# Router product with the router weights stationary in two 64-column groups, and the tokens moving

### Which function is being tuned?

```python
def hier_moe(h, w_rg, b_rg, w_re, b_re, w_eg, w_eu, w_ed):
    t = h.reshape(-1, D)
    lg = (t @ w_rg).astype(jnp.float32) + b_rg          # 4 groups
    p_g = jax.nn.softmax(lg, axis=-1)
    g_idx = jnp.argmax(lg, axis=-1)
    g_w = jnp.take_along_axis(p_g, g_idx[:, None], axis=1)
    le = jnp.einsum('nd,gde->nge', t, w_re) + b_re      # 4 groups x 8 experts
    le = jnp.take_along_axis(le, g_idx[:, None, None], axis=1)[:, 0]
    top_v, top_i = lax.top_k(le, TOP_K)
    gate = g_w * jax.nn.softmax(top_v, axis=-1)
    expert = g_idx[:, None] * EXPERTS_PER_GROUP + top_i
    y = routed_experts(t, expert, w_eg, w_eu, w_ed)
    return jnp.einsum('nk,nkd->nd', gate, y)

def trunk_layer(...):
...
    x = x + jnp.concatenate([a_out, b_out], axis=-1) @ w_out
    x = x + memory_attend(rms_norm(x, g_xattn), mem_k, mem_v, w_xq, w_xo)
    x = x + hier_moe(rms_norm(x, g_ffn), w_rg, b_rg, w_re, b_re, w_eg, w_eu, w_ed)
```

### What does the change do?

Each eighth of the contraction now has 64 columns of the router weights stationary (its own 36 and 28 of what follows, which are multiplied and ignored), and h3T moving with 128 columns. Even eighths accumulate in PSUM partitions 0 to 63, odd ones in 64 to 127. ScalarE copies the result to SBUF (`lgT`, in the place of `pcol`), and one product with `sel` (two stacked 36-column identities) adds the two halves and turns them to tokens by 36. In TensorE's order the first part stands before the residual products of the next tile, the last product between their two halves.

```diff
-        wr = sb("router_w", [P, KD, NG + NE])
+        wr_row = sb("router_w", [P, KD * (NG + NE) + HALF - NG - NE])
+        wr = wr_row[:, 0:KD * (NG + NE)].rearrange("p (k n) -> p k n", k=KD)
...
+            lgT = pcol[:].rearrange("p c n -> p (c n)")[:, 0:P]
+            sel = sb("r_sel", [P, NG + NE])
...
                     def h3T_out(i):          # ScalarE; the same in VectorE's
...
-                        need(act, S["r_psum"], i)
+                        need(act, S["lgT_psum"], i)
...
+                    def lgT_out(i):          # ScalarE
+                        act.wait_ge(S["lgT_psum"], i + 1)
+                        need(act, S["r_psum"], i)
+                        act.activation(lgT, psr[:, P:2 * P], ACT.Copy).then_inc(S["lgT_done"], 1)
                     for s in range(NT):
                         if 1 <= s < NT:
                             square1(s)
+                        if 0 <= s - 2 < NT:
+                            lgT_out(s - 2)
                         if 1 <= s < NT:
                             exps(s)
...
                 def _(dve):
+                    dve.tensor_tensor(sel[:], ident[:, 0:NG + NE], ident[:, HALF:HALF + NG + NE], ALU.add).then_inc(S["sel_done"], 1)
...
-                    def logits(i):
+                    def logits_turned(i):
                         if i < NT - 2:
                             pe.wait_ge(S["h3T_done"], i + 1)
                         else:
                             pe.wait_ge(S["h3T_last"], i - (NT - 3))
+                        need(pe, S["lgT_done"], i)
+                        for j in range(KD // LANES):
+                            for g in range(LANES):
+                                k = LANES * j + g
+                                last = pe.matmul(psr[HALF * g:HALF * g + HALF, P:2 * P], wr_row[:, (NG + NE) * k:(NG + NE) * k + HALF], h3T[:, k, :], start=(j == 0), stop=(j == KD // LANES - 1))
+                        last.then_inc(S["lgT_psum"], 1)
+
+                    def logits(i):
+                        pe.wait_ge(S["lgT_done"], i + 1)
+                        if i == 0:
+                            pe.wait_ge(S["sel_done"], 1)
                         need(pe, S["lg_done"], 2 * i)
-                        for k in range(KD):
-                            last = pe.matmul(psr[:, 0:NG + NE], h3T[:, k, :], wr[:, k, :], start=(k == 0), stop=(k == KD - 1))
-                        last.then_inc(S["r_psum"], 1)
+                        pe.matmul(psr[:, 0:NG + NE], lgT, sel[:], start=True, stop=True).then_inc(S["r_psum"], 1)
...
                             ranks(s - 3)
+                        if 0 <= s - 2 < NT:
+                            logits_turned(s - 2)
                         if 0 <= s - 1 < NT:
                             residual(s - 1, 0)
-                            residual(s - 1, 1)
                         if 0 <= s - 2 < NT:
                             logits(s - 2)
+                        if 0 <= s - 1 < NT:
+                            residual(s - 1, 1)
                     turn_p(NT - 1)
                     residual(NT - 1, 0)
                     ranks(NT - 3)
                     turn_h3(NT - 2)
                     residual(NT - 1, 1)
+                    logits_turned(NT - 2)
+                    gate_early(range(0, 2))
                     logits(NT - 2)
-                    gate_early(range(0, 5))
+                    gate_early(range(2, 5))
                     turn_h3(NT - 1)
                     ranks(NT - 2)
                     gate_early(range(5, 7))
+                    logits_turned(NT - 1)
+                    gate_early(range(7, KD))
                     logits(NT - 1)
-                    gate_early(range(7, KD))
```

More of the change, by code:

```diff
@@ L456, in _ @@
                     pool.memset(total[:], 0.0).then_inc(S["ident_set"], 1)
-                    pool.wait_ge(S["ident_set"], 4)
+                    pool.memset(wr_row[:, KD * (NG + NE):], 0.0).then_inc(S["ident_set"], 1)
+                    pool.wait_ge(S["ident_set"], 5)
                     pool.affine_select(out=ident[:], in_=ident[:], compare_op=ALU.not_equal, fill=1.0, base=0,
@@ L1467, in build @@
             zb = h3
-            small = wr[:].rearrange("p k n -> p (k n)")
+            small = wr_row
             fss = small[:, 0:6].rearrange("p (t a) -> p t a", a=2)
@@ L1482, in build @@
             names = ("consts iotas squares1 eps1 rstd1 h2T_done s_psum max_done nb_done exp_done rc_done prob_done "
-                     "p_turned pT_done pT_last h3T_last prob_out o_psum x2_done squares eps rstd h3_done turned h3T_done r_psum lg_done gmax gidx gif gexp "
+                     "p_turned pT_done pT_last h3T_last prob_out o_psum x2_done squares eps rstd h3_done turned h3T_done sel_done lgT_psum lgT_done r_psum lg_done gmax gidx gif gexp "
                      "goh lsel le8 v8 i8 i2f ef oh picked gexp2 den gate1 gate2 rank_psum rk rank slotf slot total_done ngm "
@@ L1862, in _ @@
                     h3T_out(NT - 2)
+                    lgT_out(NT - 2)
                     square2(NT - 1)
@@ L1865, in _ @@
                     h3T_out(NT - 1)
+                    lgT_out(NT - 1)
                     def silu(t):
@@ L1934, in h3T_out @@
                         dve.wait_ge(h3s_here, 16 * QUADS * (i + 1))
-                        need(dve, S["r_psum"], i)
+                        need(dve, S["lgT_psum"], i)
                         turn_split(dve, h3T[:], h3s[:]).then_inc(S["h3T_done"], 1)
```

### What did one profiled run look like?

One profiled execution on the slowest core, in us unless ns is written; L12 is line 12 of the kernel. 1 busy time (PEld: TensorE's weight loads), 2 busy tenths in 40 slices (PEclk: granted clock), 3 DMA queues, 4 the chain that ended last, 5 costly groups with the idle time before them and its releaser, 6 DMA issues.

```text
span 2373.8 us, 33734 instructions
## 1 busy us (share of the span) xinstructions
PE 2320.4 (98%) x10551; PEld 1132.0 (48%) x10552; DVE 1240.0 (52%) x3211; ACT 425.6 (18%) x997; POOL 676.6 (29%) x817
## 2 busy tenths in 40 slices
PE   8999999999999998999999998999999999999997
PEld 4444444444444574444444443444444444444443
DVE  1697787887887312455555554443434343434432
ACT  2222222222211122111111111111111111111111
POOL 1123223232232100011111123444444444444432
PEclk9999999999999999999999999999999999999999
DMA  7422322213243326654444327957597659797993
GB/s 255 164 85 76 113 64 93 94 63 113 74 146 138 147 93 231 195 178 133 125 125 125 115 82 282 356 216 290 184 373 280 247 193 374 277 368 272 361 369 141
DMA packets 160580, 451.46 MB, mean 190 GB/s; under 512 B 33298, under 2 KB 81962, under 8 KB 151898
## 3 DMA queue, kind: packets, MB, share of 16 engines
q1 hardware_dynamic: 127378, 375.54, 45.1%
q0 software_dynamic: 32624, 74.15, 8.9%
q10 hardware_dynamic: 480, 0.55, 0.1%
HBM read 363.95 MB, written 100.58 MB: 196 GB/s over the span
## 4 chain that ended last, share of the span: by engine, by line
PE 56%; issue 1%; DVE 1%; DMA 1%; POOL 0%; POOLq 0%; ACT 0%; SPq 0%; DVEq 0%; ACTq 0%
PE r_pss L2309 17%; PE r_psx L2309 11%; PE r_psx L2270 10%; PE r_pss L2250 8%; PE r_psk L2309 6%; PE r_psr L2282 1%; PE r_psr L2319 1%; PE r_pss L2319 1%; PE r_pss L2310 1%; PE r_psk L2310 0%; PE r_psx L2310 0%; DMA table_scratch<-r_val,r_slot 0%; PE r_pss L2357 0%; PE r_psk L2294 0%; DMA r_x1n<-h_scratch,e_token 0%
## 5 line engine op out<-in xcount | busy, mean ns | idle before, releaser
L866 PE MATMUL a_psz<-W 128*128 128x512 f32 x1088 | 481.3, 597 | 3.1 <-ACT W L562 2.0
L2309 PE MATMUL r_pss<-W,r_h2T 128*64 x1312 | 431.6, 487 | 3.8 <-issue 2.6
L2310 PE MATMUL r_pss<-W,r_h2T 128*64 128x256 f32 (+1 forms) x1312 | 431.6, 488 | 0.0
L671 DVE SCALAR_TENSOR_TENSOR yacc<-aext,pcol,yacc 128x256 f32<-128x256 f32 x928 | 376.8, 482 | 0.0
L866 PEld LDWEIGHTS a_psz<-W 128*128 128x128 f32 x1088 | 204.8, 192 | 243.4 <-issue 238.2
L2309 PEld LDWEIGHTS r_pss<-W,r_h2T 128*64 128x64 f32 x1312 | 180.1, 137 | 250.5 <-issue 212.0
L2309 PE MATMUL r_psx<-W,r_x1r 128*64 x656 | 294.9, 592 | 0.0
L2310 PE MATMUL r_psx<-W,r_x1r 128*64 128x512 f32 x656 | 294.9, 593 | 0.0
L2270 PE MATMUL r_psx<-W 128*128 128x512 f32 x544 | 237.7, 595 | 2.6 <-PEq L123 1.4
L2250 PE MATMUL r_pss<-W,r_h2T 128*128 128x512 f32 x480 | 209.6, 595 | 0.0
L521 POOL TENSOR_TENSOR W<-W 128x512 f32<-128x512 f32 x34 | 132.8, 3908 | 266.4 <-ACT W L648 266.4
(11 more groups left out here) (363 smaller groups left out, 2692.2 us busy)
## 6 DMA issues: line engine op xcount, KB each, us to landing
W<-in_w_expert_gate SPq DMA_DIRECT2D x32, 2048.0 KB, 9.8
W<-in_w_expert_up SPq DMA_DIRECT2D x32, 2048.0 KB
W<-in_w_expert_down SPq DMA_DIRECT2D x32, 2048.0 KB, 11.7
W<-in_x_prompt SPq DMA_DIRECT2D x32, 512.0 KB, 4.4
x_scratch<-W SPq DMA_DIRECT2D x18, 512.0 KB, 3.0
r_x1r<-x_scratch SPq DMA_DIRECT2D x17, 512.0 KB, 4.6
x_scratch<-r_x SPq DMA_DIRECT2D x17, 512.0 KB, 5.4
h_scratch<-r_h SPq DMA_DIRECT2D x17, 512.0 KB, 2.6
```

The lines of the kernel that those rows point to most:

```text
L671: ins = dve.scalar_tensor_tensor(out=out, in0=src, scalar=w, in1=yacc[:, i, :], op0=ALU.mult, op1=ALU.add)
L866: last = pe.matmul(psz[bank][:], hT[t.par][:, k, :], w_in[bank][:, k, :], start=(k == 0), stop=(k == KD - 1))
L2309: pe.matmul(out[0:HALF, :], xt[:, 0:HALF], W[:, bass.ds(base + at, n)], start=start, stop=stop)
L2310: return pe.matmul(out[HALF:P, :], xt[:, HALF:P], W[:, at:at + n], start=start, stop=stop)
```

### What were the times without the change?

| | |
|---|---|
| time, median of 3 runs | 2384.18 us (2376.67 to 2384.20) |
| profiled execution, span from first to last instruction | 2373.8 us |
| TensorE matmul busy | 2320.4 us (98%) |
| TensorE weight load busy | 1132.0 us (48%) |
| VectorE busy | 1240.0 us (52%) |
| ScalarE busy | 425.6 us (18%) |
| GpSimd busy | 676.6 us (29%) |
| mean granted TensorE clock | 0.996 |
| TensorE busy, 1000 to 1400 us (attention and routing) | 399.5 of 400 us |

### What did the forecast say?

The prediction took TensorE to bound the routing stage, without a gap in a steady tile. Waits of 40 us for h3T less 11 us of savings made 29 us slower: 2412 us, range 2397 to 2424.

### What happened to the run time?

Run time went up by 1.3%.

The changed kernel takes 2407.4 us (median, 2403.28 to 2412.43) against 2378.3 us for the kernel before in the same comparison (five runs, of which the 2384.18 us above was the median of the first three): a ratio of 1.0128, 95% interval 1.0111 to 1.0145. It is slower by 1.3%.

The account below looks back on a forecast made before the run.

Parts of the forecast that it names:

- The direction and its mechanism: Routing stage: logits moved ahead of the residual product make TensorE wait for h3T on the path; slower, chance 0.89.
- The steady waits: TensorE ahead of the residual product: a wait for h3T of 1.5 us in the shown tile, 19 us over eleven tiles.
- The first three tiles: TensorE's waits for h3T where expert weights share the DMA: worse than steady ones, adding about 21 us.
- The saving: Logits on TensorE: 1.70 us become 0.86 us plus about 0.22 us; 0.6 to 0.7 us a tile, about 11 us over 17.
- The handover: The tail after the last tile, ahead of the expert stage: claimed to stay about level.
- the strongest case for the other side: Moved DMA traffic lets h3s land some 2.5 us sooner, waits nearly vanish, 11 us saved: 2373 us; chance of faster 0.05.

### Why was the prediction right, and where its steps were off?

**The main cause.** The router's product was moved ahead of the residual product, to a place that TensorE reaches before its input h3T (the normalised tokens, turned) is ready. In the changed kernel TensorE waited 24.9 us for h3T in 14 waits; in the kernel before it never did. The cost belongs to the place and not to the form: with the old form moved to the new place the kernel took 2428.0 us (ratio 1.0230), and with the new form half a residual product later, and a token list kept ahead of a weight load, 2378.5 us (ratio 1.0010 [1.0001, 1.0019]). With h3 made 1.5 us earlier in VectorE's order, and all else as changed, the loop over the tiles shrank from 440.5 to 430.7 us.

**The direction and its mechanism were right; that the size came out, 2412 us forecast and 2407.4 us measured, owes much to luck.** The prediction compared when h3T had been ready in the kernel before with when TensorE would now ask for it, and took the wait for one on the path because the chain to h3T starts at the end of the residual product that stands behind the wait. That held. But its sum, 40 us of waits less 11 us of savings, agreed with the 29.1 us measured because errors cancelled: the waits and the saving were both too large, and the clock and the handover stood at nothing. (The forecast of 2412 us also started from 2384 us; in the comparison with the changed kernel the kernel before took 2378.3 us.) Term by term, the tiles counted from 0:

- *The steady waits were nearly right:* 1.5 us in the shown tile, 19 us for eleven tiles, which the readings of the kernel before give for tiles 4 to 14. Ten of these waited 1.33 to 1.70 us, 14.4 us in all; in the eleventh TensorE stood 1.9 us for the counts that VectorE computes right behind h3T.
- *The first three tiles were over-sized:* about 21 us forecast. Read as the prediction reads them, tiles 1, 2 and 3 give 7.9, 9.5 and 4.1 us, so these are the three; measured were 1.27, 1.78 and 1.74 us, 4.8 us. The prediction read h3T's late arrival in the kernel before and took it to stay. In the kernel before, the store of h3 for tile 1 was issued 4.8 us after an expert weight load, and the reload could follow only 8.7 us after the store (1006.39 to 1015.09). In the changed kernel the first wait pushed that store to 1016.21 us, 14 us after the weight load, and the reload followed in 2.6 us. So the first wait seems to have paid for the ones forecast here; no run tried it by itself.
- *Tile 0 was not in the sum:* its product stands in the first step of the loop, where TensorE comes to the residual product at 985.58 us and h3T is turned only at 991.97 us in the kernel before, 6.4 us later. The wait was 5.70 us, the longest of all. Kernel before, then the changed kernel:

```profile
985.58 13.90 PE L2270 MATMUL r_psx<-W 128*128 128x512 f32 x32
989.95 2.02 DVE L224 STREAM_TRANSPOSE r_h3T<-r_h3s 128x1024 f32<-128x1024 f32 x1 [6.78 <-DMA r_h3s<-h_scratch]
```

```profile
991.82 1.97 PE L2297 MATMUL r_psr<-r_h3T,router_w 128*64 128x128 f32 x16 [5.70 <-DVE r_h3T L225]
993.73 9.06 PE L2283 MATMUL r_psx<-W 128*128 128x512 f32 x16
```

- *The saving was over-sized:* 0.6 to 0.7 us a tile forecast. With the new form at a place without waits the step was 29.36 us instead of 29.70 us, so 0.34 us a tile, 5.8 us over 17 tiles and not 11. The eight paired products held TensorE for 1.02 us, not 0.86, the added product for 0.14 us, not 0.22, and cutting the residual product in two cost 0.2 us there (7.05 and 6.97 us instead of 13.82), which the prediction had left out. The Trainium skill advises, in TensorEngine Tiling (Array Packing), When to Use Tiling, to swap the operands and tile by columns two-fold where the moving side is 64 columns or fewer. The trace agrees that this is cheaper, at 1.02 us plus 0.14 us for the added product against 1.70 us, a factor of 1.5; with the cut of the residual product it is 1.25.
- *The clock was left out:* after the first wait of 5.7 us TensorE's granted clock was 0.50, its lower level of 1.2 GHz, and half a residual product took 9.06 us instead of 7.11. The same happened twice more in the changed kernel, at 1397 us after the wait of 1.9 us for the counts (8.83 us) and at 1447 us after one of 2.6 us (8.80 us, granted clock 0.65 in its first 2.6 us). Together that is 5.4 us, 1.7 of them behind the loop, and 0.9 us more on the first turned product, which held TensorE for 1.91 us. Windows of the changed kernel; the granted clock is the column after POOL's:

```profile
991.80:993.70 1.90, 1.88 (x16) 1.57 (x16) 1.30 (x2) 0.00 (x0) 0.00 (x0) 0.50 0.04 9
993.80:996.00 2.20, 2.20 (x3) 1.10 (x4) 0.00 (x0) 2.16 (x8) 0.00 (x0) 0.50 0.00 0
...
1397.00:1399.00 2.00, 2.00 (x3) 0.96 (x4) 1.92 (x8) 0.28 (x1) 0.50 (x1) 0.50 0.00 0
```

  The Trainium skill describes the same in TensorE: Matmul & The Clock Gate, HAM oscillation — how this bites in real kernels: a wait for data lets the clock fall, and the next products start cold. The trace agrees for these three waits; after the waits of 1.27 to 1.78 us for h3T in the same kernel the half product took its 7.13 us.
- *The handover was not level:* from the first score of tile 16 to the start of the expert stage (TensorE's first turn of tokens gathered by the routing's lists) the changed kernel took 87.4 us and the kernel before 83.2 us. Up to the turning of the last h3 it had lost 5.8 us (60.1 against 54.3): 1.7 us of wait for h3T in tile 14 less the saving of that tile, the wait of 2.6 us for ScalarE's copy, which was 1.2 us before, the clock fall of 1.7 us behind it, and 1.3 us on the last h3, for which TensorE waited 8.4 us after the last residual product instead of 7.2. By the trace this last is because the logits of the tile before were issued behind two expert products, and VectorE routes that tile ahead of h3. Of the 5.8 us 1.5 came back before the expert stage began. The expert stage took 905.2 us against 902.5, no more than in the kernel before with only the queue's wait added (905.8).

The loop adds up: 23.2 us of waits for h3T, 1.4 us more of the wait for the counts and 4.6 us of lowered clock, less 14 times 0.34 us, give 24.4 us, and it grew by 24.2 us.

What was named as the strongest case for the other side, h3s landing 2.5 us sooner, did happen in the early tiles: from the issue of the store to the turn it was 7.0 instead of 13.5 us in tile 1, 7.4 instead of 15.0 in tile 2 and 7.3 instead of 9.5 in tile 3. It did not in the steady ones, where it took 7.2 us and 7.0 before.

**What the form alone is worth.** In the loop it saves 2 to 3 us: 413.0 us with the new form half a residual product later, 414.4 us with the token list kept ahead as well, against 416.2 and 416.5 us for the kernel before without and with the same queue wait. Behind the loop this is lost again, but not by a fixed price: with the same order of products the handover took 83.6 us in one of the two traces and 87.0 us in the other, against 83.2 and 82.3 us. After the same waits the granted clock had stayed at 1.00 in the first, and it was 0.94 from 1416.9 to 1445.8 us and 0.78 from there to 1461.0 us in the second. So at the better place the new form is level with the kernel before to 0.1%. What it would gain with its handover put in order was not tried.

### What carries over to other kernels?

Before a product is moved in an engine's order, write down when its input was ready and when the engine would now ask for it. An input that is 16 us behind the residual product is free at 29.7 us and on the path at 14 us, and a cheaper product does not pay for that. Where the chain to the input starts at the end of the very work that stands behind the wait, the wait comes back in every step. Ask it of the first step too: the longest wait, 5.7 us, stood there. To judge a change of form, try it at a place without waits first.

### What did the runs show that I had not expected?

- A lowered clock can protect an order of transfers. Ahead of the first planned expert products TensorE had waited 2.1 us in the kernel before, and its clock stood at 0.70 in the next 3.6 us. In the kernel with the new form half a residual later it had waited 1.8 us, the clock stayed at 1.00, a 2 MB weight load was issued 0.44 us ahead of a small list instead of 1.6 us behind it, and TensorE stood for 6.8 us. The other traces go the same way: from that first turn of gathered tokens to the issue of the load it is 11.6 us in the kernel before and in the changed one, which waited 2.1 us, and 9.8 to 9.9 us in the three that waited 1.8 us or less, while the list follows in 10.0 to 10.3 us in all five. No run changed the clock by itself. The half-later experiment lost 0.36% with every wait for h3T gone; with the list kept ahead it was at 0.10%.
- Waits of one length can cost differently. With the old form moved, a wait of 1.29 us was followed by a residual product of 15.68 us and one of 1.96 us by 13.98 us. What decides between the two stays open here.
